# Layer A queries ahead of the memory projections, memory projected token-major between the A slabs, and x loaded through a DMA queue that ScalarE issues

## What was changed

The queries aq0 and aq1 and the pool input au0 become the first three slabs. The memory slabs become eight of another cut, named m00 to m13: each holds two chunks of 128 features by all 512 columns of a layer. The memory tokens are now the stationary side (two tiles of 128 tokens), the weights the moving one, 512 columns; 12 matmuls a slab accumulate keys and values token by token in the two banks of ps_s. mem_norm's gain is folded into the weights in their split, so that the memory is split once for both layers. The tokens' factors come from a second, row-major copy of the memory (1 MB, mem_rows), squared and summed by ScalarE; key heads are normed on VectorE by a factor for each token and head, then transposed by four transposes a layer. Layer 0's slabs stand before am0, layer 1's between au5 and ag0. The column sums of x move from GpSimd and VectorE to VectorE alone, x is split and squared ahead of the list, and x comes in four transfers of 408 KB, issued by ScalarE. The warming burst ahead of the first slab has 18 matmuls in place of 14, and the second burst of 6 is gone.

```diff
@@ -104,27 +103,27 @@
 STEPS = """
-KW 14 | P m0k0
-P m0k1 | KW 6 | SM mem | HS m0k0 | XM 0 | HX m0k0
-P m0v0 | RB rmem | HS m0k1 | HN m0k0 | XM 1 | HX m0k1
-P m0v1 | TV m0v0 | HN m0k1 | XA 0
-P m1k0 | TV m0v1 | XA 1
-P m1k1 | HS m1k0 | HX m1k0 | SQ 0
-P m1v0 | HS m1k1 | HN m1k0 | HX m1k1 | SQ 1
-P m1v1 | TV m1v0 | HN m1k1
-P aq0 | TV m1v1
-P aq1 | SX x | HS aq0
+KW 18 | P aq0 | XM 0 | XM 1
+P aq1 | SX x | HS aq0 | XM 2 | XM 3
 P au0 | RB rx | HS aq1 | HX aq0
-P am0 | HN aq0 | SC A0 | HX aq1
-P am1 | IV A0 | GT am0 | HN aq1 | BQ As | SC A1
-P au1 | IV A1 | GT am1 | TR A0 | SC A2 | WS 0
-P au2 | IV A2 | PV A0 | TR A1 | SC As | WS 1
-P au3 | IV As | DF 0 | PV A1 | TR A2 | WS 2
-P au4 | DF 1 | PV A2 | TR As | WS 3
-P au5 | DF 2 | PV As | GH 3 | WS 4
-P ag0 | DF 3 | WS 5
-P ag1 | GT ag0 | DF 4
-P ag2 | GT ag1 | DF 5
+P m00 | HN aq0 | HX aq1
+P m01 | HN aq1
+P m02
+P m03 | SM mem | MS 0
+P am0 | MF 0
+P am1 | GT am0 | MT mk0
+P au1 | GT am1 | SC A0 | WS 0
+P au2 | IV A0 | BQ As | SC A1 | WS 1
+P au3 | IV A1 | DF 0 | TR A0 | SC A2 | WS 2
+P au4 | IV A2 | DF 1 | PV A0 | TR A1 | SC As | WS 3
+P au5 | IV As | DF 2 | PV A1 | TR A2 | WS 4
+P m10 | DF 3 | PV A2 | TR As | WS 5
+P m11 | PV As
+P m12 | DF 4
+P m13 | MS 1
+P ag0 | DF 5 | MF 1
+P ag1 | GT ag0 | GH 3
+P ag2 | GT ag1 | MT mk1
 P ag3 | GT ag2 | MX 02
...
@@ -449,27 +457,27 @@
             gains, early = TABLES["head_mk"][0], TABLES["pscale"][0]
             dma(tables[:, 0:gains], io["tables"][:, 0:gains]).then_inc(gains_in, 16)
+            for h in range(2):
+                dma(raw[:, 0, HALVES[h]], io["w"][0, :, HALVES[h]]).then_inc(first_in[h], 16)
+            load_slab(1)
+            dma(tables[:, gains:early], io["tables"][:, gains:early]).then_inc(early_in, 16)
+            load_slab(2)
             for q in range(4):
                 two = slice(2 * q, 2 * q + 2)
                 dma(memx[:, two], io["memx"][:, two]).then_inc(mem_in[q], 16)
-                if q < 2:
-                    dma(raw[:, 0, HALVES[q]], io["w"][0, :, HALVES[q]]).then_inc(first_in[q], 16)
-            load_slab(1)
-            dma(tables[:, gains:early], io["tables"][:, gains:early]).then_inc(early_in, 16)
-            for s in range(2, 5):
+            for s in range(3, len(SLABS)):
                 load_slab(s)
-            dma(x[:, 0:4], io["x"][:, 0:4]).then_inc(x_in[0], 16)
-            load_slab(5)
-            dma(x[:, 4:8], io["x"][:, 4:8]).then_inc(x_in[1], 16)
-            for s in range(6, len(SLABS)):
-                load_slab(s)
-                if s == SLAB[AQ[1]]:
+                if s == 6:
+                    sp.wait_ge(sums_in, SUMMED["x"])
+                    dma(mem_rows, io["mem_rows"]).then_inc(rows_in, 16)
+                if s == SLAB[AGM[1]]:
                     dma(tables[:, early:], io["tables"][:, early:KEPT]).then_inc(tables_in, 16)
                     sp.wait_ge(consts_in, 2)
...
-            FIRSTS = (MEM0[0], MEM1[0], AQ[0], AO[0], BK[0], BQM[0], *BO[0:3])
+            FIRSTS = (AQ[0], AO[0], BK[0], BQM[0], *BO[0:3])
+            def project_memory(name):
+                s, layer, pair = SLAB[name], int(name[1]), int(name[2])
+                pe.wait_ge(low_in, s + 1)
+                if name == "m10":
+                    S.wait_read(pe, "As")
+                for j in range(2):
+                    kc = 2 * pair + j
+                    if layer == 0:
+                        pe.wait_ge(xm_low, kc + 1)
+                    for ws, xs in PASSES:
+                        for tile in range(2):
+                            last = mm(ps_s[:, tile], x_m[:, xs, kc, tile * P:(tile + 1) * P],
+                                      slabs[:, s % SPLIT_SLOTS, ws, HALVES[j]].rearrange("p k n -> p (k n)"),
+                                      start=(kc == 0 and ws + xs == 0), stop=(kc == KC - 1 and xs == 1))
+                last.then_inc(mem_done, 1)
+            def key_transposes(name):
+                layer = int(name[2])
+                pe.wait_ge(keys_in, layer + 1)
+                T.wait_free(pe, name)
+                for c in range(2):
+                    for tile in range(2):
+                        last = tr(ps_t[:, 0, (2 * c + tile) * P:(2 * c + tile + 1) * P],
+                                  key_n[:, (2 * tile + c) * P:(2 * tile + c + 1) * P], ident)
+                last.then_inc(T.full[0], 1)
             def project(name, part=slice(0, KC)):
...
@@ -753,23 +790,62 @@
                 act.wait_ge(raw_in[s % RAW_SLOTS], 16 * loads(s))
                 if s >= SPLIT_SLOTS:
-                    sums_of(SLABS[s - SPLIT_SLOTS])[0].wait_full(act, SLABS[s - SPLIT_SLOTS])
-                f(slabs[:, s % SPLIT_SLOTS, 0], raw[:, s % RAW_SLOTS], ACT.Copy).then_inc(high_in, 1)
+                    slab_used(act, s - SPLIT_SLOTS)
+                if SLABS[s] in MEM:
+                    memory_weights_high(s, 0)
+                    memory_weights_high(s, 1).then_inc(high_in, 1)
+                else:
+                    f(slabs[:, s % SPLIT_SLOTS, 0], raw[:, s % RAW_SLOTS], ACT.Copy).then_inc(high_in, 1)
+            def memory_weights_high(s, j):
+                return f(slabs[:, s % SPLIT_SLOTS, 0, HALVES[j]], raw[:, s % RAW_SLOTS, HALVES[j]], ACT.Copy,
+                         scale=tb("gain_m")[:, 2 * MEM.index(SLABS[s]) + j:2 * MEM.index(SLABS[s]) + j + 1])
             def split_high(dst, src, gains, kc, signal):
                 f(dst[:, 0, kc, :], src, ACT.Copy, scale=gains[:, kc:kc + 1]).then_inc(signal, 1)
-            def memory_high(layer, kcs=range(KC)):
-                gains = tb("gain_m")[:, layer * KC:(layer + 1) * KC]
-                for kc in kcs:
-                    act.wait_ge(mem_in[kc // 2], 16)
-                    split_high((x_m0, x_m1)[layer], memx[:, kc, :], gains, kc, xm_high)
+            def memory_high(pair):
+                act.wait_ge(mem_in[pair], 16)
+                for kc in (2 * pair, 2 * pair + 1):
+                    f(x_m[:, 0, kc, :], memx[:, kc, :], ACT.Copy).then_inc(xm_high, 1)
+            def token_high(pair):
+                act.wait_ge(x_in[pair], 16)
+                for kc in (2 * pair, 2 * pair + 1):
+                    split_high(x_a, x[:, kc, :], tb("gain_a"), kc, xa_high)
+            def token_squares(pair):
+                half, at = pair // 2, pair % 2 * 2 * NX
+                f(attn_flat[half][:, at:at + 2 * NX], x[:, 2 * pair:2 * pair + 2, :].rearrange("p k n -> p (k n)"), ACT.Square)\
+                    .then_inc(x_squares, 1)
+            def key_square(layer):
+                act.wait_ge(mem_done, 4 * layer + 4)
+                f(key_sq.rearrange("p (t n) -> p t n", t=2), ps_s[:, :, 0:2 * P], ACT.Square).then_inc(key_squares, 1)
+            def memory_values(layer):
+                act.wait_ge(token_rstd, SS["mem"])
+                for tile in range(2):
+                    last = f(vm[:, layer, tile, :], ps_s[:, tile, 2 * P:4 * P], ACT.Copy, scale=rstd_t[:, SS["mem"] - 1, tile:tile + 1])
+                last.then_inc(values_in, 1)
+            def key_rows(name):
+                layer = int(name[2])
+                T.wait_full(act, name)
+                f(km[:, layer].rearrange("p c n -> p (c n)"), ps_t[:, 0, :], ACT.Copy, scale=tb("head_mk")[:, layer:layer + 1])\
+                    .then_inc(T.free[0], 1)
             def head(name):
                 b = Z.wait_full(act, name)
                 i, n = head_free(act, name), width(name)
-                gain = tb("head_mk")[:, int(name[1]):int(name[1]) + 1] if name in MEM0 + MEM1 else \
+                gain = \
                     tb("head_mq")[:, 0:1] if name in AQ else tb("head_mq")[:, 1:2] if name in BQM else \
                     tb("head_k") if name in BK else tb("head_q")
...
             act.wait_ge(gains_in, 16)
-            for h, kcs in enumerate(HALVES):
-                memory_high(0, range(2 * h, 2 * h + 2))
+            for h in range(2):
                 act.wait_ge(first_in[h], 16)
-                f(slabs[:, 0, 0, kcs], raw[:, 0, kcs], ACT.Copy).then_inc(high_in if h else first_high, 1)
-            memory_high(0, range(4, 8))
+                f(slabs[:, 0, 0, HALVES[h]], raw[:, 0, HALVES[h]], ACT.Copy).then_inc(high_in if h else first_high, 1)
+                token_high(h)
+            token_high(2)
+            token_high(3)
             high(1)
-            act.wait_ge(early_in, 16)
-            f(squares_m, memx, ACT.Square).then_inc(mem_squares, 1)
+            token_squares(0)
+            token_squares(1)
+            token_squares(2)
+            token_squares(3)
             high(2)
             coming = len(SLABS)
             for kind, name in STEPS:
-                if kind in ("SC", "P", "XM", "MX", "GB") and coming < len(SLABS):
+                if kind in ("SC", "P", "MX", "GB") and coming < len(SLABS):
                     high(coming)
                     coming = len(SLABS)
...
+                    act.wait_ge(rows_in, 16)
+                    for tile in range(2):
```

(128 more changed lines are left out.)

114 lines of the change are left out of this document (54 added, 60 removed).

## The computation

```python
def rms_norm(x, g):
    y = x * rsqrt(mean(x * x, -1) + EPS)
    return y * g

def memory_kv(mem, g, w, k_gain):              # mem 256 x 1024, w 1024 x 512, for each of 2 layers
    k, v = split(rms_norm(mem, g) @ w)         # 4 heads of 64
    k = rms_norm(k.reshape(.., 4, 64), k_gain)
    return k, v

def memory_branch(qm, gm, q_gain, mk, mv):
    q = rms_norm(qm.reshape(.., 4, 64), q_gain)
    p = softmax(q @ mk.T * 64 ** -0.5)
    return (p @ mv) * silu(gm)

# layer A (x: tokens x 1024)
z = rms_norm(x, norm_a) @ w_in_a
u, gp, qm, gm = split(z)                       # 768, 768, 256, 256 columns
yp = pool_mixer(u) * silu(gp)
ym = memory_branch(qm, gm, q_gain, mem_k[0], mem_v[0])
x = x + concat(yp, ym) @ w_out_a
# layer B: keys, values and queries of x, attention in a window of 128, memory_branch with
# mem_k[1], mem_v[1], gates, output projection
# outputs: y, the pool state, the window's keys and values, mem_k and mem_v
```

## Where the time went without the edit

| what | value |
|---|---|
| time, 3 runs | 335.13, 335.14 and 315.8 us (median 335.13) |
| the profiled execution, its own time | 316.62 us |
| its span, slowest core | 314.8 us (the cores: 311.0 to 314.8) |
| granted TensorE clock, cores | 0.982 to 1.000 |
| TensorE busy | 302.3 us, 96% |
| VectorE, ScalarE, GpSimd busy | 191.3, 157.4, 102.7 us |
| TensorE's idle in the first 130 us, waits of over 0.1 us | 5.9 (VectorE, first slab), 1.3, 1.1, 0.8, 0.2 us |
| TensorE's share of the chain that ended last | 88% |
| read from HBM, written | 37.65 MB, 2.75 MB |

### Profiler output for the unedited kernel

The page is one execution under the profiler, slowest core; times in us unless marked ns, Lnnn a source line. Parts: engine busy times, 40 slices in busy tenths (PEclk is TensorE's granted clock), DMA queues, the critical chain, the costliest instruction groups (busy, mean ns, idle before and its releaser), DMA issues.

```text
span 314.8 us, 5506 instructions; the slowest of 8 cores (311.0 to 314.8 us)
## 1 busy us (share of the span) xinstructions
PE 302.3 (96%) x2110; PEld 279.5 (89%) x2110; DVE 191.3 (61%) x362; ACT 157.4 (50%) x313; POOL 102.7 (33%) x101
## 2 busy tenths in 40 slices
PE   6479999999999999999999999999999999999996
PEld 6469999999889998769999999998888888897996
DVE  0576967257645678775555548746576568674561
ACT  1693883238533233433554452557646667774420
POOL 0043026422564893000221245035962552230000
PEclk9597999999999999999999999999999999999999
DMA  6998449410751242222343331444224224132391
GB/s 86 325 278 278 147 166 324 143 67 2 221 195 69 67 136 98 103 69 67 133 136 126 101 108 67 130 138 133 70 73 130 69 67 132 70 103 104 94 267 56
DMA packets 14250, 40.51 MB, mean 129 GB/s; under 512 B 2920, under 2 KB 4720, under 8 KB 14224
## 3 DMA queue, kind: packets, MB, share of 16 engines
q1 hardware_dynamic: 14224, 40.15, 40.3%
HBM read 37.65 MB, written 2.75 MB: 128 GB/s over the span
## 4 chain that ended last, share of the span: by engine, by line
PE 88%; ACT 3%; DMA 3%; SPq 2%; POOL 2%; issue 1%; DVE 1%; ACTq 0%; DVEq 0%; POOLq 0%
PE ps_z L542 64%; PE ps_s L631 4%; PE ps_v L678 4%; PE ps_t L648 3%; PE ps_t L570 3%; DMA raw_sb<-w 3%; PE ps_t L574 2%; SPq L455 1%; ACT split_a_sb L760 1%; PE ps_t L684 1%; PE ps_h L542 1%; PE ps_h L582 1%; ACT slabs_sb L757 1%; PE ps_s L623 1%; PE ps_s L684 1%
## 5 line engine op out<-in xcount | busy, mean ns | idle before, releaser
L542 PE MATMUL ps_z<-split_a_sb,slabs_sb 128*128 128x392 f32 (+3 forms) x744 | 127.5, 330 | 7.3 <-DVE slabs_sb L1140 5.9
L542 PEld LDWEIGHTS ps_z<-split_a_sb,slabs_sb 128*128 128x128 f32 x744 | 120.6, 193 | 10.9 <-DVE slabs_sb L1140 6.1
L542 PE MATMUL ps_z<-split_b_sb,slabs_sb 128*128 128x264 f32 (+2 forms) x672 | 97.4, 303 | 0.0
L542 PEld LDWEIGHTS ps_z<-split_b_sb,slabs_sb 128*128 128x128 f32 x672 | 93.5, 189 | 3.1 <-issue 3.0
L935 DVE TENSOR_TENSOR slabs_sb<-raw_sb,slabs_sb 128x1024 fp32r<-128x1024 f32 x59 | 78.4, 1328 | 27.9 <-ACT slabs_sb L757 27.6
L757 ACT ACTIVATE slabs_sb<-raw_sb 128x1024 fp32r<-128x1024 f32 x59 | 62.2, 1054 | 8.6 <-PE ps_z L542 6.8
L1262 POOL TENSOR_TENSOR attn_sb<-attn_sb,inv_sb 128x1024 f32<-128x1024 f32 (+2 forms) x14 | 23.6, 1689 | 41.2 <-DVE inv_sb L1074 41.2
L784 ACT ACTIVATE turned_sb<-gate_sb 128x392 f32<-128x392 f32 (+1 forms) x16 | 7.7, 481 | 28.5 <-DVE gate_sb L981 28.5
L1049 DVE TENSOR_REDUCE top_sb<-ps_s 128x4 f32<-128x1024 f32 x11 | 13.5, 1225 | 9.6 <-PE ps_s L631 9.6
L760 ACT ACTIVATE split_a_sb<-x_sb,tables_sb 128x408 fp32r<-128x408 f32 (+1 forms) x16 | 9.4, 631 | 19.0 <-DVE x_sb L1124 19.0
L857 ACT ACTIVATE attn_t_sb<-ps_t 128x1024 f32<-128x1024 f32 x11 | 11.2, 1023 | 14.7 <-PE ps_t L648 14.7
(11 more groups left out here) (169 smaller groups left out, 327.8 us busy)
## 6 DMA issues: line engine op xcount, KB each, us to landing
raw_sb<-w SPq DMA_DIRECT2D x59, 512.0 KB, 3.4
x_sb<-x SPq DMA_DIRECT2D x2, 816.0 KB, 9.2
y<-x_sb SPq DMA_DIRECT2D x8, 132.0 KB
gate_sb<-memx SPq DMA_DIRECT2D x4, 256.0 KB, 8.4
mixw_sb<-mix SPq DMA_DIRECT2D x1, 896.0 KB, 6.5
raw_sb<-w SPq DMA_DIRECT2D x2, 256.0 KB, 9.4
km_s_sb<-mem_ks SPq DMA_DIRECT2D x1, 512.0 KB, 5.5
vm_s_sb<-mem_vs SPq DMA_DIRECT2D x1, 512.0 KB, 6.9
```

Of the source, the lines that this page charges most:

```text
L542: last = mm(bank[:, 0:n], slabs[:, s % SPLIT_SLOTS, ws, kc, :], src[:, xs, kc, col:col + n], start=(i == 0 and ws + xs == 0), stop=(i == K ...
```

## Measured

Change in run time: +3.4%.

| comparison | before | changed | ratio |
|---|---|---|---|
| first chip, the changed kernel and the one before side by side | 325.53 us median of 4 (315.8 to 335.14) | 326.95 us median of 4 (326.58 to 327.09) | 1.0345, interval 1.030 to 1.0389 |
| third chip, the same two kernels | 315.42 us median of 17 | 308.54 us median of 6 | 0.9782, interval 0.9755 to 0.981 |
| fourth chip, the same two kernels | 316.21 us median of 9 | 308.12 us median of 5 | 0.9763, interval 0.9735 to 0.9792 |

A forecast was written before the change was run, and what follows sets the result against it. TensorE, busy 302.3 of 314.8 us, was taken as the bound. Memory takes 10.4 us out, the front gives 3.4 us back, net 7.0 us: from 315.8 to 308.8 us, range 304.5 to 313.5.

The forecast's parts named there:

- The step that failed: Last step, whole kernel: net 7.0 us off an undisturbed time before of 315.8 us, so 308.8 us expected.
- The way to slower that was named: Front: x and first slabs land late on shared engines, ScalarE's queue stands; 12 us of gaps, 317.5 us; slower 0.04.
- The memory's own cost: Eight memory slabs on TensorE, 2.86 us each, plus key transposes about 1.0 us: 23.9 us instead of 34.3.
- What is given back in the front: First three slabs: late x, gaps and a slow clock charged at 3.4 us; first slab ends near 18 us.
- two gaps of about 1 us: Front: slab 1 split behind x, some 1 us; column sums of x hold the third slab about 1 us.
- The slow clock: Front: clock of 0.58 and 0.57 at 8 to 16 us reaching into the second slab, within the 3.4 us.

## Afterwards

### Why the prediction was wrong

The prediction was 308.8 us, faster, with a chance of 0.04 for slower; the comparison gave 326.95 us, 3.45% slower than the executions of the kernel before at 315.8 and 315.94 us.

- **The main cause of the measured 3.45% is TensorE's clock, not the work.** In all six executions of the changed kernel on the first chip, two or four cores had a mean granted clock of 0.90 and took 324 to 325 us, while the other cores of the same launch stood at 0.99 to 1.00 and took 304 to 307 us. In the profile the clock is 0.81 from about 28 to 188 us on cores 2 to 5. Two adjacent slabs of 392 columns cost 9.65 us there and 8.58 us at full clock, 1.125 times as much, and over the whole stretch core 3 falls 19.1 us further behind core 0. On two other chips, with the clock at full, the same kernel took 308.54 us against 315.42 us (ratio 0.9782, 0.9755 to 0.981) and 308.12 us against 315.68 us (0.9763, 0.9735 to 0.9792), medians of the executions at full clock. On the first chip the two slow times of the kernel before, 335.13 and 335.14 us, hold against the changed kernel's 326.95 us in the same ratio, 0.976; but no clock is on record for these two, so that they were at 0.81 is inferred from their times.
- **The step that failed** is the last one: "The undisturbed time before is 315.8 us, so I expect 308.8 us". It took the full clock for granted, for one kernel and one chip, and the range of 304.5 to 313.5 us had no room for the other case. The times before gave the warning: two of three were at 335 us, 19 us above the third, which is the size of this loss. The sum of work was near; on which level the clock would be was left out of it, and a share of the chance belonged at 326 to 328 us.
- **The way to slower that was named was another one**: two queues that share the engines make x and the slabs late, with 12 us of gaps (its 317.5 us should read 317.4: 315.8 less 10.4 plus 12). No such gaps came. The loads of x landed 5.2 to 12.1 us after issue, the last near 14 us, and TensorE waited 4 to 5 us in all for split data up to the second slab, most of it ahead of the first. With x put back on SyncE's queue the one execution at full clock took 307.73 us, and cores at full clock had spans of 304.5 us on average instead of 305.4: the second queue costs about 1 us and gains none.
- **The memory's own cost was near, in part by luck.** Said: 12 matmuls of 512 columns at 2.86 us a slab, eight key transposes at 1.0 us, all memory at 23.9 us instead of 34.3 us. Measured: 2.86 us from the first slab's start to the next group, 0.72 us for the transposes, 23.4 us in all. The 2.86 us were worked out from durations (3.12 and 4.50 us) that overlap the next group; from start to start the two slabs before took 2.96 us (36.04 to 39.00) and 4.34 us (46.60 to 50.94), and the same sum would have given 2.78 us. 10.9 us left TensorE's path. Of that the width is only a small part: with the 512 columns cut in two of 256 the kernel took 309.42 us against 308.12 us, 1.3 us. Most of the rest stood between and ahead of the old slabs: eight at 2.96 us make 23.7 of the 34.3 us, and the other 10.6 us hold the sums, head rows, value transposes and the second warming burst, 2.3 us of waits, and 2.6 us by which two slabs were stretched. How much of this the order took away and how much the new form is not shown apart. With memory first again, still token-major, the kernel took 317.3 to 319.4 us at full clock, with 9.3 us of waits for split memory slabs; but there x was also loaded ahead of the fourth slab, whose transfer ScalarE then awaited for 5.2 us.
- **What is given back in the front was a little too large.** Said: 3.4 us, first slab done near 18 us, two gaps of about 1 us. Measured at full clock on the third chip: the first slab is done at 17.0 us, the gap behind it is 0.7 us, none stands ahead of the third slab, and the stretch of the first three slabs ends at 31.73 us. The slow clock came at another place than was said: the second slab took its full-clock 4.55 us, and the third 6.24 us instead of 4.68, with a granted clock of 0.57 at 24 to 28 us on this core (1.00 on core 4 of the same launch). Before, those slabs took 46.60 to 63.20 us, 16.6 us, which from 12.28 us on would end at 28.9 us: 2.85 us given back. 10.9 less 2.85 makes 8.1 us, read from a profile of the kernel before whose own time, 316.62 us, is some 1 us above the median at full clock; the times of the two chips show 6.9 us (308.54 against 315.42) and 7.6 us (308.12 against 315.68), and 7.0 was said.
- **What stays open** is why the clock falls, and whether the change makes it likelier. Over all chips the kernel before had the low clock in 4 of 37 executions (two of them judged by their 335 us alone) and the changed kernel in 7 of 17, and that difference comes nearly all from the first chip, where both had it (2 of 4 and 6 of 6). With the variants of the changed kernel counted in, it was in 9 of 16 executions on the second chip against none of 7 of the kernel before, in 10 of 28 on the third against none of 17, and in none of 9 on the fourth against 2 of 9 (350.7 and 355.81 us). So it does not need the change, and the runs of two chips point to its being likelier with it; no run tells which part would do it. With the loads of x put back on SyncE's queue it came in 5 of 6 executions, with memory first again in 2 of 6, with TensorE held for 5 us ahead of the third slab in 7 of 12, with layer A and memory on zeros in 4 of 6, so neither the queue, the order, the unbroken front nor the front's data is needed for it. With zeros in all projections, with a hold of 12 us, and with the 512 columns cut in two it came in none of 4 each, too few to tell. Shown is its price, about 20 us each time that it strikes one pair of cores for a stretch like this one.

The Trainium skill, page "TensorE: Matmul & The Clock Gate", section "Seeing it yourself", names a third level beside the two of the clock gate: a peak-current limiter takes a die to 13/16 of 2.4 GHz once three of its cores run dense matmuls, and holds that while the load lasts. The level agrees with the traces: 13/16 is 0.8125, and they show 0.81. The rest does not: here pairs of cores were struck with the other pair of their die at full clock, the level ended near 188 us while TensorE stayed busy to the end, and 33 of 37 executions of the kernel before, whose profile has TensorE 96% busy, took 314.5 to 317.2 us, with no core under 0.97 wherever the clock is on record. By the page's rule to budget 1.95 GHz for dense work on all cores, both kernels would always stand near their slow times, 335 and 327 us (an estimate from these), and the change would still gain 8 us. The measurement decides, and by it the level differs from one execution to the next.

### What to carry to other kernels

Look at the single cores before any row: one launch in which some cores take 305 us and others 325 us for the same program points to the clock, and a kernel with TensorE busy for 97% of its span has no slack to hide it. When the times before are in two groups, price both and compare like with like; a verdict from one chip can turn the sign of a change worth 7 us. As to the design, the same token-major memory made the kernel about 10 us longer at the front than behind three slabs of 392 and 408 columns. When the order of short and long stages is changed, look at which transfers stand ahead of each stage's own: there ScalarE waited 5.2 us for the fourth slab behind the loads of x, while splitting a slab and a share of x took it 2.5 us of the 2.9 us that TensorE spends on a memory slab.

### What the runs showed of the hardware

- TensorE's granted clock was neither 1.2 nor 2.4 GHz but 0.81 of full for some 160 us. In most of the executions that had it, it struck a pair of neighbouring cores (0 and 1, 2 and 3, 4 and 5, 6 and 7) with the other pair of their die at full clock; in some it struck one pair of each die or both pairs of one. In the profiled launch it fell within 1.5 us on four cores. TensorE had been busy at full clock for 11 to 12 us on these cores before it fell, and went on being busy when it came back.
- At 0.81 the work took less than 1/0.81 = 1.23 times as long: slabs of 392 columns 1.125 times (9.65 against 8.58 us), the first four memory slabs, of 512 columns, 1.145 times (12.98 against 11.33 us from the first start to the next slab's). What sets the rest of a matmul's time is not shown.
- The time beside the span is steady: in every execution whose cores are on record, at full clock or not, the kernel's time was 1.7 to 1.9 us above the slowest core's span (308.12 and 306.3 us, 316.62 and 314.8 us, 326.83 and 325.0 us).
